# Scaling by the inverse rms moved from six hidden pairs to eight output rows, on VectorE

## The chip, the cores and the metric

The kernel runs on one core of a Trainium2 chip, alone. The metric is device time in microseconds (us). TensorE (PE) multiplies matrices, VectorE (DVE), ScalarE (ACT) and GpSimd (POOL) do the elementwise work, and SyncE (SP) issues most of the transfers. Matrix products land in PSUM, in eight banks of 128 partitions by 512 fp32 values; everything else lives in SBUF. Engines run on their own and meet at semaphores.

## The reference, cut to what matters

The model has two layers over 512 tokens of width 1024. Each layer has a SwiGLU feed-forward block, a mixer with three branches, and a second feed-forward block; a last RMSNorm ends it.

```python
def rmsnorm(x, g):
    xf = x.astype(jnp.float32)
    y = xf * lax.rsqrt(jnp.mean(xf * xf, axis=-1, keepdims=True) + EPS)
    return (y * g.astype(jnp.float32)).astype(x.dtype)

def swiglu(x, w_in, w_out):
    a, b = jnp.split(x @ w_in, 2, axis=-1)
    return (jax.nn.silu(a) * b) @ w_out

for l in range(DEPTH):
    h = h + 0.5 * swiglu(rmsnorm(h, ffn1_norm[l]), ffn1_w_in[l], ffn1_w_out[l])
    u = rmsnorm(h, mix_norm[l])
    ...   # projections, three branches, merged and added to h
    h = h + 0.5 * swiglu(rmsnorm(h, ffn2_norm[l]), ffn2_w_in[l], ffn2_w_out[l])
return rmsnorm(h, final_norm)
```

The inverse rms is one number per token. It can be applied to a product instead of to its input, since each token is one column of every product here. In `silu(a) * b`, the factor `b` enters linearly, and so do the products with `w_out`; `a` goes through the sigmoid and needs its scale before it.

## The kernel before, in words

Activations are held transposed: features on partitions, the 512 tokens along the free dimension. A tile called a row is 128 features by 512 tokens; `h` has 8 rows. Each fp32 operand is split into a rounded high part and a low part, and a product takes three matmuls (high by high, low by high, high by low).

A feed-forward block has a hidden width of 22 rows, in the groups A (8 rows), B (8) and C (6). The block walks through a fixed list of pairs (`FLOW`, from `lay_pairs`): four pairs of A made by plain products, the other pairs of `w_in` and those of `w_out` for groups A and B made by seven half-size products each (`seven_products`), and at the end the pairs 2 to 5 of group C. The function `window` on DVE lays out by hand what DVE does while PE is at a pair: it finishes the blocks of the last pair (`finish_blocks`), gates them (`gate`), takes the low parts, and prepares sums of weights for the next pair. The function of the same name on ACT does the roundings and the sigmoid.

For groups A and B, `w_out`'s products are made by pairs, and `add_rows` (line 2068) scales them by `rms` as it adds them to `h`. The six rows of group C are stored scaled: `gate` multiplies `b` by `rms` once more (line 2088). The products of group C with `w_out` come last, in `outs` on PE: 8 output rows, each 18 matmuls into one of four banks in turn. A bank can be overwritten once DVE has counted up `evacuated` for the row that it held; PE waits for that in `free_bank`.

DVE takes an output row up in `last_row` (line 2192): wait for the row's matmuls, add half of it to `h` (line 2195), and count `h_added`; ACT then makes the rounded, gained row (line 1694), and DVE makes its low part (2200) and copies the row to `h` (2202), which counts `evacuated`. ACT squares the copy, and DVE adds the square to a running sum (`add_square`, 2209) while it is at the next row. After the first feed-forward block of a layer DVE does more between the rows 0 to 3: it scales two rows of the memory tokens (`norm_mem`, 2215) and takes their low parts (`low_mem`, 2223). PE goes on there without a pause to the four units of the memory projection (lines 1217 to 1219 and 1229 to 1231), which use the same four banks in turn. The third of them needs both banks that it writes, and so the copies of the output rows 6 and 7; behind it stand the two matmuls of the mean square (lines 999 and 1000), which need the low part of the sum of squares (line 1928). After the last block of all, a loop of its own (line 2513 on) adds up the rows, and the last RMSNorm follows.

`own` is a counter of DVE's own instructions: `own.done` counts an instruction, and `own.wait` waits for its result before the next one that depends on it.

Of the kernel before, what the change touches and what calls it, by code (L numbers as in the profile page):

```python
# [11 lines left out]
ALU = mybir.AluOpType  # L12
# [288 lines left out]
def trunk(nc, xT, memT, wA, wO, wC, wM, wR, par, const, hot, out, bias_once, bias_rows):  # L301
    ctx = ExitStack()
    with ctx:
        def sb(name, shape, dt=F32, scope=ctx):
            return scope.enter_context(nc.sbuf_tensor(name, shape, dt))
# [24 lines left out]
        rms = sb("rms", [P, T])  # L330
# [134 lines left out]
        def k_at(l, f, p):  # L465
            return ffn_at(l, f) * N_K + p.n

        def s_at(l, f, p):
            return ffn_at(l, f) * N_S + p.n

        def hid_at(l, f, p):
            return ffn_at(l, f) * N_HID + p.hid
# [26 lines left out]
        def gain(at, k):  # L499
            return pr[:, bass.ds(at + k, 1)]  # L500
# [3 lines left out]
        bank = [ctx.enter_context(nc.psum_tensor(f"bank{i}", [P, 512], F32)) for i in range(BANKS - 2)]  # L504
# [124 lines left out]
        def unit_at(l, u):  # L629
            return l * UNITS + (u + 1 + SPLIT_SLOTS)  # L630
# [329 lines left out]
        def _(pe):  # L960
# [94 lines left out]
            for l in range(L):  # L1055
# [352 lines left out]
                for at in SLOTS:  # L1408
# [40 lines left out]
                    for tile, _, n, _ in PLAN[at]:  # L1449
                        if tile == AFTER:  # L1450
                            step(n)
# [28 lines left out]
        def _(act):  # L1480
# [48 lines left out]
            for l in range(L):  # L1529
# [302 lines left out]
                for at in SLOTS:  # L1832
# [24 lines left out]
                    if at == ("in", 6):  # L1857
                        act.wait_ge(c_full, l + 1)
                        act.activation(c_tok.rearrange("p b r -> p (b r)"), tbank[:, :], ACT.Copy
                                       ).then_inc(c_ready, 1)  # L1860
                    gate_at = i if kind == "in" and i >= N_IN else None
                    end = [n for tile, _, n, _ in PLAN[at] if tile == AFTER]
                    for n in end:
                        step(n, gate_at)
# [41 lines left out]
        def _(dve):  # L1906
            own = Steps(dve, vector_step)
# [55 lines left out]
            for l in range(L):  # L1963
                def ffn(f, norm_n):
                    unit, chunk = u_first[f], c_first[f]

                    def banks_of(p):
                        return bank[2 * (p.pos % 2)], bank[2 * (p.pos % 2) + 1]
# [111 lines left out]
                    def gate(p):  # L2080
                        if p.kind == "K":
                            g, n = k_at(l, f, p), hid_at(l, f, p)
                            dve.wait_ge(crossed, g + 1)
                            dve.wait_ge(k_scaled, n + 1)
                            own.done(dve.tensor_tensor(bank[2][:, :], bank[2][:, :], ta[:, :], ALU.mult))
                            own.wait()
                            if p.group == "C":
                                own.done(dve.tensor_tensor(bank[2][:, :], bank[2][:, :], rms[:, :], ALU.mult))
                                own.wait()
                            dve.wait_ge(k_sigmoid, n + 1)  # L2090
                            dve.tensor_tensor(bank[2][:, :], bank[2][:, :], sg[:, 0, :], ALU.mult).then_inc(k_gated, 1)
                            return
                        n = s_at(l, f, p)
                        a, b = banks_of(p)
                        dve.wait_ge(sigmoid_ready, n + 1)
                        own.done(dve.tensor_tensor(ta[:, :], a[:, :], sg[:, 0, :], ALU.mult))
                        own.wait()
                        dve.wait_ge(unit_used, unit_at(l, unit + p.unit + 1))
                        dve.tensor_tensor(obank[:, :], b[:, :], ta[:, :], ALU.mult).then_inc(evacuated, 2)
# [28 lines left out]
                    def window(last, now, then):  # L2128

                        seven_then = then is not None and then.kind != "S"  # L2130
                        seven_now = now is not None and now.kind != "S"
                        if last is not None:
                            if last.kind != "S":
                                finish_blocks(last)
                            if last.kind == "O":
                                add_rows(last)
                            else:
                                gate(last)
                        if seven_now:
                            low_late(now, "A22")  # L2140
                        if last is not None and last.kind != "O":
                            low(last)
                        if last is not None and last.kind == "K" and in_couple(last):
                            couple_sums(last)
                        if seven_now:
                            low_late(now, "S4")
                        elif now is not None:
                            scale_first(now)
                        if seven_then:
                            sum_two(then)  # L2150
                            sum_four(then)
                        if seven_now:
                            mix_first(now)
                        if seven_then:
                            low_s2(then)
                        if seven_now:
                            mix_two(now)
# [34 lines left out]
                def last_row(k, unit, n_from, g, hi, lo):  # L2192
                    n, ps = l * 24 + k + n_from + 1, bank[k % BANKS][:, :]
                    dve.wait_ge(unit_used, unit_at(l, unit + OUT_UNIT + k))
                    dve.scalar_tensor_tensor(ps, ps, 0.5, h[:, k, :], ALU.mult, ALU.add).then_inc(h_added, 1)
                    if k:
                        add_square(k - 1, n - 1)
                    dve.wait_ge(h_added, n - KD)
                    dve.wait_ge(u_high, n)
                    dve.scalar_tensor_tensor(lo[:, k, :], ps, gain(g, k), hi[:, k, :].bitcast(F32),  # L2200
                                             ALU.mult, ALU.subtract).then_inc(u_ready, 1)
                    dve.tensor_copy(h[:, k, :], ps).then_inc(evacuated, 1)
                    if k == KD - 1:
                        add_square(k, n)

                def add_square(k, n):
                    dve.wait_ge(squared, n)
                    dve.wait_ge(ssq_added, n - 1)
                    dve.tensor_tensor(ssq[:, :], sbank[k % 2][:, :], ssq[:, :], ALU.add).then_inc(ssq_added, 1)
# [24 lines left out]
                for k in range(KD):  # L2234
                    if k < 4:
                        norm_mem(k)
                    last_row(k, 0, 8, G_MIX, u1H, u1L)
                    if k < 4:
                        low_mem(k)
# [266 lines left out]
                if l < L - 1:  # L2506
                    own.restart()
                    for k in range(KD):
                        last_row(k, U_FFN2, 24, G_NEXT, u0H, u0L)
                    own.restart()  # L2510

            own.restart()
            for k in range(KD):
                total = bank[k % BANKS][:, :]
                dve.wait_ge(unit_used, unit_at(L - 1, U_FFN2 + OUT_UNIT + k))
                dve.scalar_tensor_tensor(total, total, 0.5, h[:, k, :], ALU.mult, ALU.add).then_inc(h_added, 1)
                if k < KD - 1:
                    dve.wait_ge(squared, L * 24 + (k + 1))
                    dve.wait_ge(ssq_added, L * 24 + k)
                    dve.tensor_tensor(ssq[:, :], sbank[k % 2][:, :], ssq[:, :], ALU.add).then_inc(ssq_added, 1)  # L2520
# [71 lines left out]
```

## Time and profile before

| | us |
|---|---|
| median of 3 runs (2123.33 to 2124.62) | 2123.61 |
| the profiled execution's own time | 2122.92 |
| its span, first to last instruction | 2121.1 |
| PE busy in the span | 2102.7 (99%) |
| DVE busy | 1580.7 (75%) |
| POOL busy | 1504.0 (71%) |
| ACT busy | 1117.8 (53%) |

The times in the trace are counted from the span's start; the 1.8 us between the span and the execution's time lie outside it. The mean granted clock of TensorE is 0.998 of full speed. In the rows, a start in us is followed by the duration in us; the brackets hold the idle time of the engine before the instruction, and who ended it.

### The profile page before, as it was taken

The numbers are of one execution on the slowest core, as the hardware profiler recorded it, in microseconds if no ns is written. First come the engines' busy times: TensorE is split into PE (matmuls) and PEld (weight loads), VectorE is DVE, ScalarE is ACT, GpSimd is POOL, SyncE is SP. The second block draws the span as 40 slices with busy tenths as digits, with TensorE's granted clock in tenths as the row PEclk, the third lists the DMA queues.
The fourth block names the chain that finished last, engine by engine and source line by source line (L and its number), as shares of the span: only waits on it lengthen the run. The fifth ranks groups of instructions, "written<-read, shape, count | busy, mean of one in ns | idle before, by whom it ended". The sixth has DMA issues, their size and how long they took to land.

```text
span 2121.1 us, 39255 instructions
## 1 busy us (share of the span) xinstructions
PE 2102.7 (99%) x13990; PEld 1914.6 (90%) x13990; DVE 1580.7 (75%) x2828; ACT 1117.8 (53%) x2211; POOL 1504.0 (71%) x1134
## 2 busy tenths in 40 slices
PE   9999999999999999999999999999999999999997
PEld 6999998878888899999889999988888888999996
DVE  6888887578755578888768888866887455788884
ACT  5656653544553356665356565435445533656652
POOL 6988877644436678887779888785444475988874
PEclk9999999999999999999999999999999999999999
DMA  5333334222223323333324333342222132333332
GB/s 174 117 125 101 115 118 138 98 71 65 75 55 95 100 86 115 100 105 111 100 89 136 101 103 123 112 152 80 65 75 63 52 115 90 100 105 102 113 95 84
DMA packets 95233, 213.16 MB, mean 100 GB/s; under 512 B 10400, under 2 KB 13640, under 8 KB 94792
## 3 DMA queue, kind: packets, MB, share of 16 engines
q1 hardware_dynamic: 90864, 205.42, 30.6%
q10 hardware_dynamic: 4184, 5.31, 0.7%
q8 instruction: 112, 1.84, 0.4%
q14 instruction: 73, 0.60, 0.1%
HBM read 208.58 MB, written 3.68 MB: 100 GB/s over the span
## 4 chain that ended last, share of the span: by engine, by line
PE 96%; DVE 0%; ACT 0%; issue 0%; DVEq 0%
PE banks_two L1112 9%; PE banks_two L1113 9%; PE banks_two L1114 9%; PE bank L1112 7%; PE bank L1114 7%; PE bank L1113 7%; PE bank L980 6%; PE bank L981 6%; PE bank L982 6%; PE banks_two L980 5%; PE banks_two L982 4%; PE banks_two L981 4%; PE tbank L1345 1%; PE bank L1178 1%; PE bank L1177 1%; PE bank L1176 1%
## 5 line engine op out<-in xcount | busy, mean ns | idle before, releaser
L815 POOL TENSOR_SCALAR wH<-raw 128x1024 fp32r<-128x1024 f32 (+2 forms) x184 | 173.2, 941 | 392.3 <-PE bank L982 207.1
L818 POOL TENSOR_TENSOR wL<-raw,wH 128x1024 fp32r<-128x1024 f32 (+2 forms) x184 | 389.3, 2116 | 15.4
L860 POOL TENSOR_TENSOR wL<-wS,wH 128x512 fp32r<-128x512 f32 x208 | 268.4, 1301 | 30.9 <-ACT wH L1561 28.2
L860 POOL TENSOR_TENSOR wL<-raw,wH 128x512 fp32r<-128x512 f32 x208 | 267.0, 1301 | 9.8 <-ACT wH L1567 7.3
L1112 PE MATMUL banks_two<-u1H,wH 128*128 128x256 f32 x864 | 244.6, 283 | 0.7 <-issue 0.7
L1113 PE MATMUL banks_two<-u1H,wL 128*128 128x256 f32 x864 | 244.5, 283 | 0.0
L1114 PE MATMUL banks_two<-u1L,wH 128*128 128x256 f32 x864 | 244.5, 283 | 0.0
L1567 ACT ACTIVATE wH<-raw 128x512 fp32r<-128x512 f32 x208 | 130.4, 629 | 155.1 <-PE bank L1114 154.8
L866 POOL TENSOR_TENSOR wS<-raw 128x512 f32<-128x512 f32 x104 | 135.1, 1299 | 85.5 <-issue 56.7
L980 PE MATMUL bank<-u1H,wH 128*128 128x512 f32 x480 | 191.1, 398 | 0.0
L981 PE MATMUL bank<-u1H,wL 128*128 128x512 f32 x480 | 187.5, 391 | 0.0
L982 PE MATMUL bank<-u1L,wH 128*128 128x512 f32 x480 | 187.4, 390 | 0.0
L1112 PEld LDWEIGHTS banks_two<-u1H,wH 128*128 128x128 f32 x864 | 165.9, 192 | 0.9 <-issue 0.9
L1114 PEld LDWEIGHTS banks_two<-u1L,wH 128*128 128x128 f32 x864 | 165.9, 192 | 0.0
L1113 PEld LDWEIGHTS banks_two<-u1H,wL 128*128 128x128 f32 x864 | 165.9, 192 | 0.0
L1112 PE MATMUL bank<-u0H,wH 128*128 128x256 f32 x576 | 163.2, 283 | 0.0
L1113 PE MATMUL bank<-u0H,wL 128*128 128x256 f32 x576 | 163.0, 283 | 0.0
L1114 PE MATMUL bank<-u0L,wH 128*128 128x256 f32 x576 | 163.0, 283 | 0.0
L872 POOL TENSOR_TENSOR wS<-raw 128x512 f32<-128x512 f32 x104 | 135.0, 1298 | 38.4 <-PE banks_two L1114 38.4
L1561 ACT ACTIVATE wH<-wS 128x512 fp32r<-128x512 f32 x208 | 130.3, 626 | 30.8 <-POOL wS L872 19.1
L1574 ACT ACTIVATE wH<-sbank 128x512 fp32r<-128x512 f32 x104 | 62.2, 598 | 155.8 <-DVE sbank L2008 152.6
L1112 PEld LDWEIGHTS bank<-u0H,wH 128*128 128x128 f32 x576 | 110.6, 192 | 0.2
(415 smaller groups left out, 7181.5 us busy)
## 6 DMA issues: line engine op xcount, KB each, us to landing
raw<-in_wA SPq DMA_DIRECT2D x296, 256.0 KB, 3.0
raw<-in_wM SPq DMA_DIRECT2D x96, 512.0 KB, 3.5
raw<-in_wO SPq DMA_DIRECT2D x128, 256.0 KB, 2.9
raw<-in_wA SPq DMA_DIRECT2D x28, 512.0 KB, 3.6
raw<-in_wC SPq DMA_DIRECT2D x32, 384.0 KB, 3.0
raw<-in_wR SPq DMA_DIRECT2D x32, 256.0 KB, 2.7
keep<-in_memT SPq DMA_DIRECT2D x4, 512.0 KB, 3.3
mem<-in_memT SPq DMA_DIRECT2D x2, 1024.0 KB, 5.8
```

Of the source, the lines that this page charges most:

```text
L815: pool.tensor_scalar(wH[:, w, 0:cols], raw[:, slot, 0:cols], 1.0, 0.0, ALU.mult, ALU.add).then_inc(rounded, 1)
L818: pool.tensor_tensor(wL[:, w, 0:cols], raw[:, slot, 0:cols], wH[:, w, 0:cols].bitcast(F32), ALU.subtract).then_inc(split_done, 1)
L860: pool.tensor_tensor(half_slot(wL_flat, n), full, half_slot(wH_flat, n).bitcast(F32), ALU.subtract).then_inc(pool_low, 1)
L866: pool.tensor_tensor(half_slot(wS, weights_at("S3", g)), quarter("A11"), quarter("A21"), ALU.subtract).then_inc(pool_sum, 1)
L872: pool.tensor_tensor(half_slot(wS, weights_at("S1", g)), quarter("A21"), quarter("A22"), ALU.add).then_inc(pool_sum, 1)
L980: pe.matmul(dst, a, hi[:, k, :], start=first and i == 0, stop=False)
L981: pe.matmul(dst, b, hi[:, k, :], start=False, stop=False)
L982: mm = pe.matmul(dst, a, lo[:, k, :], start=False, stop=last and i == len(tiles) - 1)
L1112: pe.matmul(dst, a, hi, start=begin and k == 0, stop=False)
L1113: pe.matmul(dst, b, hi, start=False, stop=False)
L1114: mm = pe.matmul(dst, a, lo, start=False, stop=end and k == 3)
L1567: act.activation(half_slot(wH_flat, weights_at(name, g)), quarter(name), ACT.Copy).then_inc(k_rounded, 1)
```

## The change

`gate` no longer multiplies the pairs of group C by `rms`. In place of it, each of the 8 output rows of group C's product is multiplied by `rms` in PSUM, as the first thing that DVE does with it, both in `last_row` and in the loop after the last block. Each of the new instructions is followed by a wait for its result. Nothing is changed on the other engines.

```diff
                             own.done(dve.tensor_tensor(bank[2][:, :], bank[2][:, :], ta[:, :], ALU.mult))
                             own.wait()
-                            if p.group == "C":
-                                own.done(dve.tensor_tensor(bank[2][:, :], bank[2][:, :], rms[:, :], ALU.mult))
-                                own.wait()
                             dve.wait_ge(k_sigmoid, n + 1)
                             dve.tensor_tensor(bank[2][:, :], bank[2][:, :], sg[:, 0, :], ALU.mult).then_inc(k_gated, 1)
...
                 def last_row(k, unit, n_from, g, hi, lo):
                     n, ps = l * 24 + k + n_from + 1, bank[k % BANKS][:, :]
                     dve.wait_ge(unit_used, unit_at(l, unit + OUT_UNIT + k))
+                    own.done(dve.tensor_tensor(ps, ps, rms[:, :], ALU.mult))
+                    own.wait()
                     dve.scalar_tensor_tensor(ps, ps, 0.5, h[:, k, :], ALU.mult, ALU.add).then_inc(h_added, 1)
...
                 total = bank[k % BANKS][:, :]
                 dve.wait_ge(unit_used, unit_at(L - 1, U_FFN2 + OUT_UNIT + k))
+                own.done(dve.tensor_tensor(total, total, rms[:, :], ALU.mult))
+                own.wait()
                 dve.scalar_tensor_tensor(total, total, 0.5, h[:, k, :], ALU.mult, ALU.add).then_inc(h_added, 1)
```

On DVE, at the end of the first feed-forward block of layer 0, from the gating of the last pair of group C (into `banks_two`) to the add of output row 0 (into `bank`), the kernel before has:

```order
L2085 TENSOR_TENSOR banks_two<-banks_two,ta 128x512
L2088 TENSOR_TENSOR banks_two<-banks_two,rms 128x512
L2091 TENSOR_TENSOR banks_two<-banks_two,sg 128x512
L2106 TENSOR_TENSOR far4L<-banks_two,far4H 128x512
L669 ISA
L2175 MEMSET ssq 128x512
L669 ISA
L1916 SCALAR_TENSOR_TENSOR tbank<-tbank,mem_rms 128x256
L1918 SCALAR_TENSOR_TENSOR tbank<-tbank,mem_rms 128x256
L1920 SCALAR_TENSOR_TENSOR tbank<-tbank,mem_rms 128x256
L2215 TENSOR_TENSOR obank<-mem,tbank 128x512
L2195 SCALAR_TENSOR_TENSOR bank<-bank,h 128x512
```

The changed kernel has there, on the same engine:

```order
L2085 TENSOR_TENSOR banks_two<-banks_two,ta 128x512
L2088 TENSOR_TENSOR banks_two<-banks_two,sg 128x512
L2103 TENSOR_TENSOR far4L<-banks_two,far4H 128x512
L669 ISA
L2172 MEMSET ssq 128x512
L669 ISA
L1916 SCALAR_TENSOR_TENSOR tbank<-tbank,mem_rms 128x256
L1918 SCALAR_TENSOR_TENSOR tbank<-tbank,mem_rms 128x256
L1920 SCALAR_TENSOR_TENSOR tbank<-tbank,mem_rms 128x256
L2214 TENSOR_TENSOR obank<-mem,tbank 128x512
L2192 TENSOR_TENSOR bank<-bank,rms 128x512
L2194 SCALAR_TENSOR_TENSOR bank<-bank,h 128x512
```

One instruction has left the gating, and one stands ahead of the add; the same is found ahead of each of the 8 adds.

On DVE after the last matmul of the program, from the last two output rows (in `banks_two`) to the last inverse rms (into `rms`), the kernel before has:

```order
L2520 TENSOR_TENSOR ssq<-sbank,ssq 128x512
L2516 SCALAR_TENSOR_TENSOR banks_two<-banks_two,h 128x512
L1916 SCALAR_TENSOR_TENSOR obank<-obank,rms 128x512
L1918 SCALAR_TENSOR_TENSOR obank<-obank,rms 128x512
L1920 SCALAR_TENSOR_TENSOR rms<-obank,rms 128x512
```

The changed kernel has there:

```order
L2521 TENSOR_TENSOR ssq<-sbank,ssq 128x512
L2515 TENSOR_TENSOR banks_two<-banks_two,rms 128x512
L2517 SCALAR_TENSOR_TENSOR banks_two<-banks_two,h 128x512
L1916 SCALAR_TENSOR_TENSOR obank<-obank,rms 128x512
L1918 SCALAR_TENSOR_TENSOR obank<-obank,rms 128x512
L1920 SCALAR_TENSOR_TENSOR rms<-obank,rms 128x512
```

The new instruction (2515) stands between the last row's matmuls and its add.

## Rows read from the trace of the kernel before

**Rows 1.** Busy time by stretch: length, then PE, PEld, DVE, ACT, POOL, granted clock, DMA.

```profile
85.00:2106.00 2021.00, 2020.08 (x13554) 1846.81 (x13553) 1514.05 (x2720) 1063.11 (x2117) 1434.71 (x1075) 1.00 0.31 98
```

**Rows 2.** One line of the kernel: the scaling in `gate`.

```profile
L2088 DVE TENSOR_TENSOR banks_two<-banks_two,rms x24: 699/700/700, 110.3 to 2076.6; 128x512 f32<-128x512 f32 x24
```

**Rows 3.** Timeline of DVE at the last pair of group C, layer 0.

```profile
321.96 0.70 DVE L2088 TENSOR_TENSOR banks_two<-banks_two,rms 128x512 f32<-128x512 f32 x1
322.70 0.70 DVE L2091 TENSOR_TENSOR banks_two<-banks_two,sg 128x512 f32<-128x512 f32 x1
```

**Rows 4.** Timeline of DVE, output rows 0 and 1, first block of layer 0.

```profile
327.95 0.70 DVE L2215 TENSOR_TENSOR obank<-mem,tbank 128x512 f32<-128x512 f32 x1 [0.21 <-DVE tbank L1920]
328.55 0.69 DVE L2195 SCALAR_TENSOR_TENSOR bank<-bank,h 128x512 f32<-128x512 f32 x1
330.27 0.75 DVE L2200 SCALAR_TENSOR_TENSOR u1L<-bank,pr,u1H 128x512 fp32r<-128x512 f32 x1 [1.02 <-ACT u1H L1694]
...
332.44 0.69 DVE L2215 TENSOR_TENSOR obank<-mem,tbank 128x512 f32<-128x512 f32 x1
333.04 0.69 DVE L2195 SCALAR_TENSOR_TENSOR bank<-bank,h 128x512 f32<-128x512 f32 x1
...
334.69 0.75 DVE L2200 SCALAR_TENSOR_TENSOR u1L<-bank,pr,u1H 128x512 fp32r<-128x512 f32 x1 [0.36 <-ACT u1H L1694]
```

**Rows 5.** Timeline of ACT beside them, and at output row 4.

```profile
329.47 0.69 ACT L1694 ACTIVATE u1H<-bank,pr 128x512 fp32r<-128x512 f32 x1
...
333.17 0.84 ACT L1707 ACTIVATE yH<-obank,pr 128x256 fp32r<-128x256 f32 x2 [0.91 <-DVE obank L2215]
333.89 0.69 ACT L1694 ACTIVATE u1H<-bank,pr 128x512 fp32r<-128x512 f32 x1
...
346.30 0.69 ACT L1694 ACTIVATE u1H<-bank,pr 128x512 fp32r<-128x512 f32 x1 [0.79 <-DVE bank L2195]
```

**Rows 6.** Timeline of DVE: output row 4's add, output row 7's copy.

```profile
345.57 0.69 DVE L2195 SCALAR_TENSOR_TENSOR bank<-bank,h 128x512 f32<-128x512 f32 x1
...
356.10 0.68 DVE L2202 COPY h<-banks_two 128x512 f32<-128x512 f32 x1
```

**Rows 7.** Timeline of PE: third unit of the memory projection, then the mean square.

```profile
358.10 0.28 PE L1229 MATMUL banks_two<-wH,yH 128*128 128x256 f32 x1
...
360.98 0.40 PE L999 MATMUL obank<-ssqH,over_d 128*128 128x512 f32 x1
```

**Rows 8.** Timeline of DVE and POOL at the low part of the sum.

```profile
358.84 1.44 DVE L1928 TENSOR_TENSOR ssqL<-ssq,ssqH 128x512 fp32r<-128x512 f32 x1 [0.70 <-ACT ssqH L1497]
...
357.32 2.41 POOL L818 TENSOR_TENSOR wL<-raw,wH 128x1024 fp32r<-128x1024 f32 x1
...
361.50 2.42 POOL L818 TENSOR_TENSOR wL<-raw,wH 128x1024 fp32r<-128x1024 f32 x1
```

**Rows 9.** The same copy on DVE and third unit on PE in layer 1.

```profile
1402.78 0.68 DVE L2202 COPY h<-banks_two 128x512 f32<-128x512 f32 x1
...
1404.79 0.28 PE L1229 MATMUL banks_two<-wH,yH 128*128 128x256 f32 x1
```

**Rows 10.** Timeline between the layers: ACT's last row, PE's first use of it.

```profile
1060.77 0.69 ACT L1694 ACTIVATE u0H<-banks_two,pr 128x512 fp32r<-128x512 f32 x1 [1.29 <-DVE banks_two L2195]
...
1063.01 0.39 PE L1009 MATMUL bank<-u0H,wH 128*128 128x512 f32 x1
```

**Rows 11.** Timeline after the last output row: DVE's add, PE's last matmuls.

```profile
2106.69 0.70 DVE L2516 SCALAR_TENSOR_TENSOR banks_two<-banks_two,h 128x512 f32<-128x512 f32 x1 [2.04 <-PE banks_two L1178]
...
2108.07 1.12 PE L1477 MATMUL obank<-ta,over_d 128*128 128x512 f32 x2 [0.56 <-ACT ta L1892]
```

**Rows 12.** Busy time by stretch, as rows 1, behind PE's last matmul.

```profile
2110.00:2112.00 2.00, 0.00 (x0) 0.00 (x0) 1.25 (x2) 0.65 (x2) 0.00 (x0) 0.71 0.00 0
```

**Rows 13.** Timeline of PE at the launch: first and last of six matmuls.

```profile
8.94 0.63 PE L1032 MATMUL bank<-u0H,wL 128*128 128x512 f32 x1
...
11.07 0.63 PE L1036 MATMUL bank<-u0L,wH 128*128 128x512 f32 x1
```

## The prediction

> **What bounds the kernel now.** I read the busy times by stretch first. Between 85 us and 2106 us PE is busy for 2020.08 of 2021.00 us at the full granted clock [rows 1]. So in that stretch no other engine can be made to end the work earlier: whatever VectorE saves there, PE has 0.92 us of idle time to give back. The end can only move in two ways: PE is made to wait where it did not, or the chain ahead of PE's first work or behind its last gets longer or shorter. The chain of waits says the same: it runs along PE up to 2106 us and over VectorE and ScalarE behind it. So I looked in the timeline at each place where PE waits for something that the change delays, and measured how long the thing had been ready.
>
> **What the change removes.** 24 scalings of 0.70 us (line 2088) [rows 2]. Each stands in a chain of dependent instructions, the next of which starts 0.74 us later [rows 3]; so 0.74 us goes from each of 24 gatings, 17.8 us of VectorE. None of it is on the path of the end, since it lies where PE does not wait. It buys at most the 0.92 us above. I count it as 0, with one use: behind the last pair of a block all that VectorE does next starts 0.74 us earlier.
>
> **What it adds.** 8 scalings ahead of the adds of four blocks, 32 in all, of the same form and tile, so 0.70 us each, and 0.74 us until the dependent add can start. The four places differ.
>
> *Last block of layer 1.* Output row 7's add starts at 2106.69, after PE's last product, and all that follows hangs on it: the square, PE's last matmuls, which wait for ScalarE's square `ta` [rows 11], the root, the output. The scaling comes in front: +0.74 us, fully exposed. The earlier rows have time: VectorE idles 2.04 us ahead of this add [rows 11].
>
> *Last block of layer 0.* PE goes on to the next layer and needs ScalarE's row 7 at 1063.01 [rows 10]. That row was made from 1060.77 to 1061.46; 0.74 us later it is ready at 1062.20, still 0.81 us ahead of its use. ScalarE idled 1.29 us for VectorE's add there [rows 10], so neither is backed up. Price 0. If that cover were gone the price would be up to 0.74 us.
>
> *First block of each layer.* Here VectorE is loaded: it handles the memory rows between output rows 0 to 3 and is behind PE. I follow the delay from row to row, in layer 0.
> - Row 0. All starts 0.74 us earlier, thanks to the last gating: the memory scaling at 327.21 instead of 327.95. The next instruction starts 0.60 us after it [rows 4]; that is now the scaling, at 327.81, and the add follows at 328.55, exactly where it was. It ends at 329.24; ScalarE follows an add by 0.04 us (345.57 + 0.69, then 346.30) [rows 5, 6], so its rounded row starts at 329.28 and not at 329.47 [rows 5]. The low part waits for that [rows 4]: row 0 ends 0.19 us early.
> - Row 1. The memory scaling comes at 332.25, the new scaling at 332.85, the add at 333.59 to 334.28, ScalarE's row at 334.32. Before, ScalarE was held to 333.89 by the two memory rows that it started at 333.17 [rows 5]; now it waits for the add. So row 1 is 0.43 us late: a row here costs 0.62 us and not 0.74 us, as 0.12 us falls into a wait that was there.
> - Rows 2 and 3 repeat it: 1.05 us and 1.67 us late.
> - Rows 4 to 7 have no memory rows, and ScalarE waits for the add already [rows 5]. Each costs the full 0.74 us: 2.41, 3.15, 3.89, 4.63 us late.
>
> Row 7's copy moves from 356.10 to 360.73 and ends, after 0.68 us [rows 6], at 361.41. PE's third unit of the memory projection needs that bank. It started at 358.10 [rows 7], when the copy had been done for 1.32 us. Now PE starts at 361.45: a wait of 3.35 us where there was none. Behind the copy stand VectorE's last add of squares, ScalarE's rounding, and the low part of the sum (line 1928). That moves from 358.84 to 363.47. PE needs it after its third unit, which takes 2.88 us (358.10 to 360.98) [rows 7], so at 364.33. In the trace the low part took 1.44 us, twice the 0.70 us of a scaling of the same size [rows 2], and ended at 360.28, 0.55 us behind the end of a POOL instruction (357.32 + 2.41 = 359.73); the next such POOL instruction ends at 363.92 [rows 8], and it is released by work ahead of PE's wait. I take it that the low part ends 0.55 us behind this one too, at 364.47, and PE goes on at 364.51: 3.53 us late. In layer 1 the copy and the third unit stand as far apart (1402.78 and 1404.79, against 356.10 and 358.10) [rows 9], so the same holds there, and nothing behind gives it back, as PE has no idle time later.
>
> **The clock.** A waiting PE can lose its clock. Behind the program's last matmuls the granted clock is 0.71 over 2110 to 2112 [rows 12]: half speed (1.2 of 2.4 GHz) from about 2110.8 on. PE's last matmuls ended at 2109.19 (2108.07 + 1.12), and 0.56 us of idle time lay ahead of them [rows 11]. So it fell 1.6 us after PE's last work. A wait of 3.35 us is longer, but dense work stands on both sides of it, which the tail does not show. The price: at the launch six matmuls of 512 columns ran from 8.94 to 11.07 [rows 13], a pitch of 0.426 us; 256 columns at that clock are then estimated at 0.213 us, against 0.120 us in the third unit (2.88 us for 24) [rows 7]. A slow stretch at least as long as the 2.6 us that these six take costs 2.6 x (1 - 0.120 / 0.213) = 1.1 us; as it began before the first of them, I take 1.3 us. Bounds are 0 and 1.3 us at each wait; I take it at one of the two.
>
> The Trainium skill's page "TensorE: Matmul & The Clock Gate" (Part 1: The HAM clock gate) states that half rate is the default state, that activity lifts it, and that the array falls back after idling. The granted clock in rows 12 agrees. By that rule alone both waits would lose the clock and the sum would be 1.3 us higher than mine; by rows 1 alone, where it never falls in spite of 0.92 us of scattered idle time, it would be 1.3 us lower.
>
> **The sum.** 2 x 3.53 + 0.74 = 7.8 us, and 1.3 us for the clock: 9.1 us. The profiled execution took 2122.92 us (span 2121.1 us), so it comes to 2132.0 us. The median of the runs is 0.69 us above that execution: 2132.7 us, 0.43% more than before.
>
> **Rivals.**
> 1. *The waits without any loss of clock.* For it: dense work before the wait and at once behind it. Against: the fall in the tail [rows 12]. 7.8 us: 2131.4 us.
> 2. *Both waits lose the clock* (the page's rule, as a mechanism here: PE halves behind each wait until it has worked again for as long as at the launch). For it: both waits are longer than the 1.6 us after which it fell in the tail [rows 11, 12]. 10.4 us: 2134.0 us.
> 3. *The backlog is smaller than I follow it.* VectorE idles 1.02 us at row 0 and 0.36 us at row 1 for ScalarE [rows 4]. If the scalings found room for half their length there, row 7 would be some 2.0 us late, and PE would wait 0.7 us in each layer. With 0.74 us at the end that makes 2.1 us: 2125.7 us, which cannot be told from no change. Against: the scaling stands ahead of the add that ScalarE waits for.
> 4. *No wait at all: not slower.* PE passes the third unit if row 7 is late by less than the 1.32 us of reserve, that is, if a row costs less than (1.32 + 0.74) / 8 = 0.26 us, in both layers. Then only the tail is left: 2124.3 us. If, beyond that, the relief of the 24 gatings gave PE back all its 0.92 us, the time would be 2123.4 us; nothing in the profile gives more. Against: 0.70 us for each instruction of this form, 24 of 24 [rows 2].
>
> **How the numbers follow.** Clock lost at one wait: 0.36, at 2132.7 us. At none: 0.26, at 2131.4. At both: 0.22, at 2134.0. Smaller backlog: 0.09, spread from 2125 to 2130. No wait: 0.07, near 2124. The time holds within 0.2% (4.2 us here, about what a measurement of this kernel can tell from no change) up to 2127.9 us. Slower: the first three and a part of the fourth, 0.88. Same: 0.11. Faster needs more than PE has to give: 0.01. The first three cases reach from 2131.4 to 2134.0 us; a term for which I have one row only (the clock's price, the low part behind POOL) can move them by 2 us at either end, and I let the lower end take in part of the fourth: 2128.5 to 2136 us.
>
> **What would show it.** In the timeline after, PE waits about 3.4 us ahead of line 1229 in each layer, released by VectorE's copy of output row 7 (line 2201), and later by about 0.2 us for the low part (line 1928). The scalings (lines 2192 and 2515) take 0.70 us, 24 and 8 of them. Row 7's copy starts some 4.6 us late against the end of PE's products. No PE wait appears between the layers at line 1009, nor at the pairs of group C. The last add starts 0.74 us later behind PE's last product. The granted clock dips below 1 behind one of the two waits. I am wrong if PE shows no wait at line 1229, if a wait appears at another place, or if the pairs of group C get shorter on PE.

## The result, and the profile after

The changed kernel takes 2134.84 us (median of 4 runs, 2134.03 to 2135.51), against 2123.49 us for the kernel before (4 runs): 1.0053 times as long, with a 95% interval of 1.004 to 1.0065. That is 11.35 us more; the forecast was 9.1 us.

| | before | after |
|---|---|---|
| median of the runs, us | 2123.49 | 2134.84 |
| the profiled execution's own time | 2122.92 | 2135.51 |
| its span | 2121.1 | 2133.7 |
| PE busy | 2102.7 | 2105.6 |
| DVE busy | 1580.7 | 1586.0 |
| mean granted clock | 0.998 | 0.996 |

VectorE is busy 5.3 us longer: 24 scalings of 0.70 us are gone and 32 have come. PE does the same work, yet is busy 2.9 us longer, which points to slower matmuls; the rest of the difference is idle time. PE's waits (what for, who released it, us in total, times, the longest) have a new first line:

```profile
PE banks_two L1229 <- DVE h L2201: 6.8, 2, 3.6
...
PE obank L1477 <- ACT ta L1892: 1.3, 1, 1.3
```

The timeline of PE shows both places of the first line, and the last matmuls:

```profile
359.56 0.28 PE L1219 MATMUL bank<-yL,wH 128*128 128x256 f32 x1
363.06 0.36 PE L1229 MATMUL banks_two<-wH,yH 128*128 128x256 f32 x1 [3.23 <-DVE h L2201]
...
364.55 0.41 PE L1229 MATMUL banks_two<-wH,yH 128*128 128x256 f32 x1
364.76 0.41 PE L1230 MATMUL banks_two<-wL,yH 128*128 128x256 f32 x1
...
367.51 0.40 PE L999 MATMUL obank<-ssqH,over_d 128*128 128x512 f32 x1
...
1415.06 0.55 PE L1229 MATMUL banks_two<-wH,yH 128*128 128x256 f32 x1 [3.59 <-DVE h L2201]
...
1419.52 0.40 PE L999 MATMUL obank<-ssqH,over_d 128*128 128x512 f32 x1
...
2120.67 1.12 PE L1477 MATMUL obank<-ta,over_d 128*128 128x512 f32 x2 [1.29 <-ACT ta L1892]
```

In layer 0 the last matmul before the wait starts at 359.56; a matmul of this size starts 0.12 us behind the one before it, so the third memory unit was due at 359.68 and started at 363.06: 3.38 us late. In [rows 7] it started at 358.10 without a wait. That is 1.58 us ahead of 359.68, and this shift holds for all that comes before the wait: in this execution the launch was slower. Before comparing a time of this trace with one of before, 1.58 us is taken off. The unit itself takes 4.45 us (363.06 to 367.51) instead of 2.88 us [rows 7], 1.57 us more: its matmuls start 0.21 us apart (364.55, 364.76) and not 0.12 us. In layer 1 the unit was due at 1404.79 + 1.58 + 3.38 + 1.57 = 1411.32 [rows 9]; it starts 3.74 us late, and takes 4.46 us. The last matmuls now wait 1.29 us instead of 0.56 us [rows 11], 0.73 us more.

So the account is 3.38 + 1.57 + 3.74 + 1.58 + 0.73 = 11.0 us, of the 11.35 us between the medians. The rest is within the scatter of the runs: the two profiled executions differ by 12.59 us (2135.51 and 2122.92 us), and 11.0 us with the 1.58 us of the slower launch make 12.58 us.

The busy times by stretch (length, then PE, PEld, DVE, ACT, POOL, granted clock, DMA) say why the unit is slow:

```profile
85.00:2112.00 2027.00, 2018.56 (x13533) 1845.82 (x13533) 1515.43 (x2726) 1062.74 (x2117) 1436.57 (x1076) 1.00 0.32 98
363.80:367.20 3.40, 3.40 (x18) 3.40 (x18) 2.70 (x4) 1.91 (x2) 2.22 (x1) 0.50 0.86 265
367.60:371.00 3.40, 3.40 (x28) 3.31 (x27) 1.34 (x2) 1.32 (x2) 3.07 (x2) 1.00 0.64 237
1415.80:1419.20 3.40, 3.40 (x21) 3.40 (x20) 1.83 (x4) 1.92 (x2) 1.28 (x1) 0.61 0.99 358
```

The first row is the one that answers to [rows 1]: PE is idle for 8.44 us in it, where it was idle for 0.92 us. (0.70 us of the 8.44 us is a pause at 86.03 us, which both kernels have; in the trace of before it lies at 84.44 us, outside [rows 1].) In the second PE is fully busy and the granted clock is 0.50, so half speed (1.2 of 2.4 GHz): 18 matmuls in 3.40 us. In the third, right behind it, 28 matmuls at full speed. The fourth is the same unit in layer 1. The mean of the program, 0.996, hides all of it.

VectorE's timeline shows the backlog that makes PE wait:

```profile
329.40 0.69 DVE L2192 TENSOR_TENSOR bank<-bank,rms 128x512 f32<-128x512 f32 x1
330.13 0.70 DVE L2194 SCALAR_TENSOR_TENSOR bank<-bank,h 128x512 f32<-128x512 f32 x1
331.66 0.75 DVE L2199 SCALAR_TENSOR_TENSOR u1L<-bank,pr,u1H 128x512 fp32r<-128x512 f32 x1 [0.84 <-ACT u1H L1694]
...
336.69 0.75 DVE L2199 SCALAR_TENSOR_TENSOR u1L<-bank,pr,u1H 128x512 fp32r<-128x512 f32 x1 [0.24 <-ACT u1H L1694]
...
362.24 0.68 DVE L2201 COPY h<-banks_two 128x512 f32<-128x512 f32 x1
...
364.97 1.59 DVE L1928 TENSOR_TENSOR ssqL<-ssq,ssqH 128x512 fp32r<-128x512 f32 x1 [0.70 <-ACT ssqH L1497]
...
1383.64 0.75 DVE L2199 SCALAR_TENSOR_TENSOR u1L<-bank,pr,u1H 128x512 fp32r<-128x512 f32 x1 [1.18 <-ACT u1H L1694]
...
2118.56 0.70 DVE L2515 TENSOR_TENSOR banks_two<-banks_two,rms 128x512 f32<-128x512 f32 x1 [1.31 <-PE banks_two L1178]
2119.29 0.70 DVE L2517 SCALAR_TENSOR_TENSOR banks_two<-banks_two,h 128x512 f32<-128x512 f32 x1
```

Less the shift, row 0's low part starts at 330.08, 0.19 us earlier than in [rows 4]; row 1's at 335.11, 0.42 us later; row 7's copy at 360.66, 4.56 us later than in [rows 6]. By the trace's own times the copy ends at 362.92, and PE starts 0.14 us behind that, at 363.06. VectorE's idle time of 0.36 us ahead of row 1's low part [rows 4] has shrunk to 0.24 us, so the scaling found 0.12 us of room there. At the end the add starts 0.73 us behind the scaling, which stands where the add stood.

### The profile page after: what moved, and what is told of

It is laid out like the page before. It is cut to its first block, busy times and chain, and to the rows that moved or that the text cites. A ratio compares the mean times of both kernels' runs of the same rounds, so it can differ in the third digit from the quotient of the medians.

```text
span 2133.7 us, 39263 instructions
## 1 busy us (share of the span) xinstructions
PE 2105.6 (99%) x13990; PEld 1917.2 (90%) x13990; DVE 1586.0 (74%) x2836; ACT 1117.8 (52%) x2211; POOL 1503.3 (70%) x1134
## 4 chain that ended last, share of the span: by engine, by line
PE 92%; DVE 3%; ACT 1%; issue 0%; DVEq 0%
PE banks_two L1112 9%; PE banks_two L1114 9%; PE banks_two L1113 9%; PE bank L1112 7%; PE bank L1114 7%; PE bank L1113 7%; PE bank L980 6%; PE bank L981 6%; PE bank L982 6%; PE banks_two L980 5%; PE banks_two L981 4%; PE banks_two L982 4%; PE tbank L1345 1%; ACT u1H L1694 1%; PE bank L1176 1%; PE banks_two L1176 1%
```

## Experiments

Theory A: the time comes from VectorE's backlog in the first block of each layer (a PE wait, and behind it a stretch at half clock), and 0.73 us from the end. The rivals: the added work costs wherever it stands (B); the removed scalings give PE something back (C); the head start that the last gating leaves is worth nothing (D); the slow unit does not come from PE's idling (E); PE's wait grows with all that VectorE does, not with what goes beyond the reserve of row 7's copy (F); the wait comes from the chain of one row through VectorE and ScalarE (G). Diffs are against the changed kernel. The kernel before took 2123.64 us beside the first four runs and 2123.76 us beside the last four.

**The change in the first blocks alone** (e1; the loop at the end has no scaling), and **in the second blocks alone** (e2: the same with `f == 0` and `n_from == 24`, and the loop at the end keeps its scaling):

```diff
+                            if p.group == "C" and f == 1:
+                                own.done(dve.tensor_tensor(bank[2][:, :], bank[2][:, :], rms[:, :], ALU.mult))
+                                own.wait()
...
-                    own.done(dve.tensor_tensor(ps, ps, rms[:, :], ALU.mult))
-                    own.wait()
+                    if n_from == 8:
+                        own.done(dve.tensor_tensor(ps, ps, rms[:, :], ALU.mult))
+                        own.wait()
```

> The change is kept in the first feed-forward block of each layer only; the second blocks are as before. Theory A (the loss is PE's wait ahead of the third memory unit, twice, with a slow clock behind it, and 0.74 us at the tail): only the tail's 0.74 us goes, so about 2134.1 us (changed kernel 2134.8, before 2123.5), two PE waits of 3.3 to 3.8 us released by row 7's copy. Rival B (every output row of every block costs PE something): half of the loss goes, about 2129.2 us.

> The change is kept in the second feed-forward block of each layer only, the last one of the program among them. Theory A: no PE wait between 85 us and the last product, only the tail's scaling: before plus 0.74 us, about 2124.2 us. Rival B: half of the loss stays, about 2129.2 us.

Measured: 2134.32 us (2133.26 to 2134.53; ratio 1.0047, 1.003 to 1.0064) and 2123.89 us (ratio 1.0001, 0.9992 to 1.0011). 10.7 us lies in the first blocks, and B falls. In e1's timeline of PE the wait is the one of the changed kernel:

```profile
361.81 0.55 PE L1229 MATMUL banks_two<-wH,yH 128*128 128x256 f32 x1 [3.23 <-DVE h L2205]
...
370.83 0.40 PE L980 MATMUL bank<-u1H,wH 128*128 128x512 f32 x1
...
1414.69 0.36 PE L1229 MATMUL banks_two<-wH,yH 128*128 128x256 f32 x1 [3.24 <-DVE h L2205]
...
1422.46 0.40 PE L980 MATMUL bank<-u1H,wH 128*128 128x512 f32 x1
```

In the timeline of PE in the kernel before, the same matmuls of line 980, behind the fourth unit, are:

```profile
364.31 0.40 PE L980 MATMUL bank<-u1H,wH 128*128 128x512 f32 x1
...
1410.99 0.40 PE L980 MATMUL bank<-u1H,wH 128*128 128x512 f32 x1
```

E1's busy times by stretch show a longer slow stretch in layer 0:

```profile
360.00:364.00 4.00, 2.19 (x10) 2.22 (x11) 2.40 (x5) 1.74 (x4) 2.56 (x2) 0.65 0.63 148
363.00:367.00 4.00, 4.00 (x21) 4.00 (x20) 2.38 (x4) 1.91 (x2) 1.86 (x1) 0.50 0.92 264
367.00:368.00 1.00, 1.00 (x5) 0.81 (x4) 0.00 (x0) 0.00 (x0) 0.57 (x1) 0.50 1.07 399
```

From 361.81 to line 980's first matmul at 370.83 it takes 9.02 us, where before it took 6.21 us (358.10 to 364.31): the clock costs 2.8 us here. In layer 1 it costs 1.57 us by the same measure (1414.69 to 1422.46, 7.77 us, for 6.20 us from 1404.79 to 1410.99). So a lost clock has no one price. In layer 0 of e1 it was low before the unit began: 0.65 over 360 to 364 us is 2.8 us at 0.50, and PE worked there only from 361.81 on. Its work then ran at half speed up to 368 us, 6.2 us, where in the changed kernel it was 3.4 us. Why it fell earlier there was not found. In e2's timeline of PE the wait that grew is the last:

```profile
2109.17 1.13 PE L1477 MATMUL obank<-ta,over_d 128*128 128x512 f32 x2 [1.30 <-ACT ta L1892]
```

That is 0.74 us more than in [rows 11], and there is no wait between the layers. The median moved by 0.25 us, less than that, which the interval (up to 0.11%, 2.3 us) allows.

**Only the removal** (e3: no scaling ahead of the adds either):

```diff
-                    own.done(dve.tensor_tensor(ps, ps, rms[:, :], ALU.mult))
-                    own.wait()
...
-                own.done(dve.tensor_tensor(total, total, rms[:, :], ALU.mult))
-                own.wait()
```

**Only the addition** (e4: `gate` scales group C as before):

```diff
+                            if p.group == "C":
+                                own.done(dve.tensor_tensor(bank[2][:, :], bank[2][:, :], rms[:, :], ALU.mult))
+                                own.wait()
```

> The scaling leaves the gating of group C and is put nowhere; the third group's part of the outputs stays unscaled. Theory A: VectorE has 24 instructions of 0.70 us less and PE gains nothing: 2123.5 us, at most 0.9 us less. Rival C (the relief of the pairs pays by shorter pairs, 0.74 us each for some of 24): 2110 to 2120 us.

> The scaling stays in the gating and is also done at the output rows, so the third group is scaled twice. Theory A: VectorE loses its head start of 0.74 us ahead of row 0, so each PE wait is 0.74 us longer, about 4.1 to 4.5 us: 2136.3 us. Rival D (the head start is worth nothing, as row 0 waits for PE anyway): 2134.8 us.

Measured: 2123.65 us (ratio 1.0001, 0.9992 to 1.0011) and 2136.06 us (ratio 1.0056, 1.0039 to 1.0073). C falls: with 24 instructions less, VectorE is busy 1565.2 us for 1580.7 us, and that moved nothing that can be measured. The waits of PE in e4 hold:

```profile
PE banks_two L1229 <- DVE h L2204: 7.9, 2, 4.0
```

Each is 3.97 us in the timeline, so 0.74 us longer in layer 0 than in the changed kernel (3.23 us): the one gating ahead of the rows, and only that, was worth something, which D had at nothing. D falls. The medians alone (1.2 us apart, ranges that nearly touch) would not settle A against D; the waits do. By the measure used for e1, from the third unit's start to line 980, the clock costs 2.3 us in layer 0 (362.57 to 371.05) and 1.5 us in layer 1 (1415.63 to 1423.33).

**The wait filled** (e5): ahead of the third unit PE makes 27 more matmuls of 256 columns into a tile that nobody reads.

```diff
+                    if i == 2:
+                        w = (U_MEM + i) % SPLIT_SLOTS
+                        for _n in range(27):
+                            pe.matmul(tbank[:, 0:M], wH[:, w, 0:P], mem_hi[:, 0, :], start=True, stop=True)
```

> The changed kernel, with 27 needless matmuls of 256 columns (0.12 us each, 3.24 us in all, into a bank that nobody reads) ahead of the third memory unit, where PE waits. Theory A (behind each wait PE works at half clock for about 3.4 us, which costs 1.57 us): with PE at work in the wait the clock stays at full, and the third unit takes 2.9 us again instead of 4.45: 2134.8 less 3.1, about 2131.7 us. Rival E (the third unit is slow for another reason, such as the engines that work beside it): about 2134.8 us, third unit still 4.4 us.

Measured: 2132.25 us (2131.84 to 2132.48; ratio 1.0039, 1.0025 to 1.0053), 2.6 us less than the changed kernel although PE does 54 matmuls more. The timeline of PE in e5, layer 0 (the third unit is at line 1233 here, the low part of the sum at 1932):

```profile
358.75 3.40 PE L1213 MATMUL tbank<-yH,wH 128*128 128x256 f32 x27
362.15 0.36 PE L1233 MATMUL banks_two<-wH,yH 128*128 128x256 f32 x1
...
365.81 0.47 PE L999 MATMUL obank<-ssqH,over_d 128*128 128x512 f32 x1 [0.55 <-DVE ssqL L1932]
```

The busy times of e5 in the third unit:

```profile
362.20:365.00 2.80, 2.80 (x24) 2.80 (x24) 1.63 (x2) 2.02 (x3) 2.72 (x2) 1.00 0.78 221
```

The timeline of POOL and VectorE beside it:

```profile
362.70 2.42 POOL L818 TENSOR_TENSOR wL<-raw,wH 128x1024 fp32r<-128x1024 f32 x1
...
364.07 1.60 DVE L1932 TENSOR_TENSOR ssqL<-ssq,ssqH 128x512 fp32r<-128x512 f32 x1 [0.70 <-ACT ssqH L1501]
```

The unit is as late, but runs at the full clock: the idling of PE is what costs the clock, and E falls. And now the wait that the changed kernel did not show appears: PE is at the mean square before the low part is there. The expectation missed that: from 362.15 to 365.81 is 3.66 us, 0.78 us more than 2.88 us. With 3.40 us in layer 0, 3.74 us in layer 1 (3.40 us of matmuls and a wait of 0.34 us) and 0.73 us at the end that makes 8.7 us; measured 8.5 us.

**Half the rows** of the first blocks: only 4 to 7 scaled (e6), only 0 to 3 (e7).

```diff
# e6; e7 has k < 4 in place of k >= 4
+                    if n_from == 24 or k >= 4:
+                        own.done(dve.tensor_tensor(ps, ps, rms[:, :], ALU.mult))
+                        own.wait()
```

> The changed kernel, but in the first blocks only the output rows 4 to 7 are scaled; rows 0 to 3 stay unscaled there. Theory A (each scaled row shifts row 7's copy by 0.74 us, 0.74 us of head start and 1.32 us of reserve come off): copy 2.22 us late, PE waits about 1.0 us in each layer; with the clock kept 2126.3 us, with half clock behind each wait 2129.4 us. Rival F (PE's wait grows with what VectorE does in total, not with the reserve): half of the loss, about 2129 us with waits of 1.7 us or more.

> The changed kernel, but in the first blocks only the output rows 0 to 3 are scaled; rows 4 to 7 stay unscaled there. Theory A (a row costs 0.62 us here, since 0.12 us fall into ScalarE's wait, less the head start): copy 1.67 us late, PE waits about 0.4 us in each layer, clock kept: 2125.1 us. Rival F: half of the loss, about 2129 us.

Measured: 2126.98 us (ratio 1.0013, 1.0003 to 1.0023) and 2126.89 us (ratio 1.0012, 1.0003 to 1.0022). The timeline of PE in e6, layer 0:

```profile
360.79 0.36 PE L1229 MATMUL banks_two<-wH,yH 128*128 128x256 f32 x1 [0.88 <-DVE h L2202]
...
363.94 0.47 PE L999 MATMUL obank<-ssqH,over_d 128*128 128x512 f32 x1
```

The busy times of e6 around it, the granted clock third from the end:

```profile
360.00:364.00 4.00, 3.15 (x25) 3.01 (x25) 2.63 (x5) 2.52 (x3) 3.07 (x3) 1.00 0.76 224
```

The timeline of PE in e7, at the same place:

```profile
359.74 0.36 PE L1229 MATMUL banks_two<-wH,yH 128*128 128x256 f32 x1 [0.30 <-DVE h L2202]
...
363.06 0.47 PE L999 MATMUL obank<-ssqH,over_d 128*128 128x512 f32 x1 [0.21 <-DVE ssqL L1928]
```

The timeline of POOL and VectorE in e7 beside it:

```profile
361.32 1.06 POOL L815 TENSOR_SCALAR wH<-raw 128x1024 fp32r<-128x1024 f32 x1 [0.42 <-DMA raw<-in_wM]
...
361.65 1.26 DVE L1928 TENSOR_TENSOR ssqL<-ssq,ssqH 128x512 fp32r<-128x512 f32 x1 [0.70 <-ACT ssqH L1497]
```

The waits at line 1229 come out as A had them, 0.88 and 0.30 us (about 1.0 and 0.45 us late by the starts), and the clock stays at 1.00. F falls. Both times lie above their expectation, e7's by 1.8 us, and one part of that is the low part again, which A had left out: in e7 the unit's end is held up by 0.44 us in layer 0 (363.06 less 359.74 is 3.32 us for 2.88 us) and by 0.55 us in layer 1 (1407.39 to 1410.82), in e6 by 0.27 and 0.05 us. With them e6 comes to 3.1 us (measured 3.2) and e7 to 2.6 us (measured 3.1). What is left of e7's median, 0.5 us, is most likely the launch. In the profiled execution of e7 the third unit was already due 1.19 us later than in [rows 7] before any wait there; with 2.6 us that makes 3.8 us, of the 4.0 us between this execution (2126.93 us) and the profiled one of before (2122.92 us). The runs of the kernel before alone differ by 1.9 us (2123.14 to 2125.07).

**ScalarE copies the rows** of the first blocks from PSUM to `h`, in place of VectorE (e8); every scaling stays.

```diff
                     act.activation(hi[:, k, :], bank[k % BANKS][:, :], ACT.Copy, scale=gain(g, k)).then_inc(u_high, 1)
+                    if n_from == 8:
+                        act.wait_ge(u_ready, n)
+                        act.activation(h[:, k, :], bank[k % BANKS][:, :], ACT.Copy).then_inc(evacuated, 1)
...
-                    dve.tensor_copy(h[:, k, :], ps).then_inc(evacuated, 1)
+                    if n_from == 24:
+                        dve.tensor_copy(h[:, k, :], ps).then_inc(evacuated, 1)
```

> The changed kernel, but in the first blocks ScalarE copies the output rows to h instead of VectorE, which saves VectorE some 0.6 us in each row, 4.8 us by row 7. Theory A (PE waits for VectorE's backlog and for nothing else): row 7's bank is free about 0.8 us ahead of PE's third unit, no wait, full clock; only the tail's 0.74 us is left: 2124.2 us. Rival G (the wait comes from the chain of one row through VectorE and ScalarE, which is now longer): PE still waits, above 2130 us.

Measured: 2124.36 us (ratio 1.0005, 0.9995 to 1.0014). In VectorE's timeline two scalings in a row stand 2.92 us apart:

```profile
350.99 0.69 DVE L2195 TENSOR_TENSOR banks_two<-banks_two,rms 128x512 f32<-128x512 f32 x1
...
353.91 0.69 DVE L2195 TENSOR_TENSOR banks_two<-banks_two,rms 128x512 f32<-128x512 f32 x1
```

In the changed kernel a row takes 3.52 us there, before 2.78 us. The timeline of PE in e8 has the last matmul of the second unit and the first of the third:

```profile
358.31 0.28 PE L1219 MATMUL bank<-yL,wH 128*128 128x256 f32 x1
358.44 0.28 PE L1229 MATMUL banks_two<-wH,yH 128*128 128x256 f32 x1
```

With 0.60 us taken from a row VectorE is back near its old pace, the third unit starts right behind the second, and 10.5 of the 11.35 us are gone. G falls: ScalarE has 0.60 us more to do in each row, and PE does not wait. The cause is VectorE's occupancy for each row, not the scaling as such. This kernel does not beat the one before, as PE had only 0.92 us to give in all of [rows 1]; no experiment points to one that does.

## Why the prediction was right, and where it missed

- *Removal at nothing*: right (e3, 2123.65 us).
- *End, 0.74 us*: right, 0.73 us in the timeline.
- *Between the layers, nothing*: right; e2 shows no wait there.
- *First blocks, row by row*: right for layer 0. Row 0 was forecast 0.19 us early, row 1 0.43 us late and row 7's copy 4.63 us late; they are 0.19 us early, 0.42 and 4.56 us late, and PE starts 3.38 us late for the forecast 3.35 us. That this is so close is in part luck: the copy was 0.07 us less late than forecast, and PE started 0.14 us behind it, not 0.04 us. Rival 3 (a smaller backlog) needed room in VectorE's idle time; only 0.18 us of it was used at row 0 (1.02 to 0.84 us) and 0.12 us at row 1.
- *The same in layer 1*: 0.36 us too low (3.74 against 3.38 us). There row 0's low part starts 0.34 us later behind ScalarE's row (idle 1.18 against 0.84 us). The same 0.34 us (idle 1.18 us, at 1382.03) stands in layer 1 of e5, whose VectorE runs the same instructions and whose third unit is 3.74 us late there too. In e1 and e4 both layers wait alike, so it is not a property of the layer; its cause stays open.
- *The low part, 0.18 us at each wait*: missed as a term here. In layer 0 it ended at 366.56, 0.95 us before PE came for it at 367.51, because the slow clock stretched the third unit. In layer 1 it took only 0.69 us (1416.97 to 1417.66), as the POOL instruction beside it was 0.11 us from its end when it started. The mechanism is there: where the clock is kept it does hold PE up, by 0.78 us in e5 and 0.44 us in e7.
- *The clock at one of the two waits*: this step failed, and with it the likeliest case. Both waits lost it, which is rival 2. I had weighed the dense work on both sides against the fall in [rows 12], and dense work does not help: in all six waits of 3.2 us or more in these traces (two each in the changed kernel, e1 and e4) the granted clock fell during or behind them, in the four of 0.9 us or less (e6, e7) and in the filled ones (e5) it did not.
- *The clock's price, 1.3 us*: too small; 1.57 and 1.58 us, up to 2.8 us in e1. I had read its length off six matmuls of the launch as a lower bound and added too little. That these ran at half speed was taken from their pitch, since the granted clock reads 1.00 over 8.40 to 11.50 us in that trace; the pitch estimated from them, 0.213 us for 256 columns, is the 0.21 us measured behind the waits at 0.50.

By these the sum is mended: 2 x 3.35 + 0.36 + 2 x 1.58 + 0.74 = 11.0 us. The range held because its upper end left room for just the two terms of the clock that missed; the other two, 0.36 us too much for the low parts and 0.36 us too little for layer 1, cancel by luck.

The Trainium skill's page "TensorE: Matmul & The Clock Gate" (Part 1: The HAM clock gate) has the array fall back to half rate after idling. The traces agree, with 0.50 over 363.8 to 367.2 behind the wait and 1.00 in e5, where the gap is filled.

## What to carry to other kernels

Where an elementwise step may stand at several places, its number of runs says little: 24 of them off a place with slack were worth nothing (e3), and 16 at a place without it cost nearly everything (e1). Where one engine sets the pace of a chain of rows, multiply what a row gains in time by the number of rows, and compare that with the reserve of the last buffer in the chain (here 4.6 us against 1.3 us). And where PE would wait for some 3 us or more, as here, price the half clock behind the wait too, and not only the wait.

## What the runs showed of the hardware

- The clock, with the numbers above: behind waits of 3.2 to 4.0 us PE runs at half clock on work that is dense at once, and the price differs (1.5 to 2.8 us) even where the wait does not (3.23 us in layer 0 of both the changed kernel and e1). It follows how long PE's work runs at 0.50: 3.4 us of it cost 1.6 us, 6.2 us cost 2.8 us. The waits of 1.3 us ahead of the last matmuls left the granted clock at 1.00 (2119.3 to 2123.0 in the changed kernel), though only two matmuls follow them. Whether waits between 1.3 and 3.2 us cost it was not tried.
- A low part of two SBUF operands (line 1928) that takes 0.69 us where POOL's instruction has ended (e5, layer 1, at 1415.34) takes up to 2.15 us beside one (e3, at 358.57). In the 15 places of the ten traces where the POOL instruction went on for 0.37 us or more behind its start, it ends 0.53 to 0.56 us behind that instruction's end: 365.67 against 365.12 in e5, 362.91 against 362.38 in e7, where it is a shorter POOL instruction (line 815) that it waits out. The Trainium skill's page "SBUF — State Buffer" (Who interferes with whom) says that a VectorE instruction with two SBUF inputs contends with a GpSimd instruction that reads SBUF; these rows agree.
